# A fused two-block model: the first block's projections in three one-pass products, another order of the experts' slots, the result stored in parts

## The diff under test

The first block's w_in and w_out products are made as in the layers: ScalarE copies each unit of 1024 columns rounded into a unit buffer, VectorE writes the rest, and TensorE makes three one-pass products. 32 units pass through the four buffers, and the layers' counts start at 32. The rows are split too, the first eight blocks one at a time, so that ak's products start at the first block; the turned y is split by ScalarE and then VectorE. Both tiles of rg take their four units from the buffers in turn. Since the unit buffers lie in `moe_ring`, the experts' slots are ordered `wide`, the ring's pairs, `moe_ring`, `turned_and_rows`, and `moe_ring` is loaded after w_out's products. w_out's parts come in the order of their use. A ring slot is given back when its second unit's first product runs. At the end of each layer the second tile is added in two halves of 512 columns, and the result is stored in three parts: tile 0, and each half of tile 1.

```diff
@@ -59,6 +59,11 @@
 assert len(POS_ADA) == ADA_SLOTS
 POS_WOUT = _pos
 POS_LAYER = POS_WOUT + 4
+FIRST_UNIT = {name: 4 * i for i, (name, _) in enumerate(IN_PIECES)}
+FIRST_UNIT["out"] = 4 * len(IN_PIECES)
+FIRST_UNITS = FIRST_UNIT["out"] + KT
+FIRST_SLOT = [POS_IN[name, half] for name, _ in IN_PIECES for half in range(2)] + list(range(POS_WOUT, POS_LAYER))
+OUT_ORDER = list(range(4, KT)) + list(range(4))
 BIG = 8
 BIG_SLOT = 2 * SLOT
 EXPERT_SLOTS = 12
@@ -289,19 +294,19 @@
 
         def ring_pair(m):
 
-            return (POS_LAYER + 2 * (m - 3)) % R
+            return (POS_LAYER + 2 * (m - 1)) % R
 
         def big(i, *dims):
 
             m = i % BIG
-            if m < 3:
-                v = moe_ring[:, m, :]
-            elif m == 6:
+            if m == 0:
                 v = wide.rearrange("p a n -> p (a n)")
-            elif m == 7:
+            elif m < 4:
+                v = ring[:, ring_pair(m):ring_pair(m) + 2, :].rearrange("p a n -> p (a n)")
+            elif m < 7:
+                v = moe_ring[:, m - 4, :]
+            else:
                 v = turned_and_rows
-            else:
-                v = ring[:, ring_pair(m):ring_pair(m) + 2, :].rearrange("p a n -> p (a n)")
             return v.rearrange("p (a b) -> p a b", a=dims[0])
 
 
...
@@ -419,6 +424,10 @@
             v = units[:, part, u % UNIT_BUFFERS, 0:n]
             return v.rearrange("p (k n) -> p k n", k=dims[0]) if len(dims) == 2 else v
 
+        def first_part(n):
+
+            return slot(FIRST_SLOT[n // 2], SLOT)[:, (n % 2) * UNIT:(n % 2 + 1) * UNIT]
+
         def half_slot(u, width):
 
...
@@ -435,7 +444,7 @@
                 if pos >= R:
                     sp.wait_ge(S["slot_used"], before + (pos - R + 1))
                 if POS_LAYER <= pos < POS_LAYER + R:
-                    sp.wait_ge(S["big_used"], BIG + MOE_SLOTS - 4 + (pos - POS_LAYER) // 2)
+                    sp.wait_ge(S["big_used"], BIG + MOE_SLOTS - 6 + (pos - POS_LAYER) // 2)
                 n = 1
                 for s in src.shape[1:]:
                     n *= s
@@ -482,14 +491,16 @@
                         i += 1
                 small_fills(name)
             for i in range(4):
-                fill(POS_WOUT + i, w_out[:, 2 * i:2 * i + 2, :])
+                fill(POS_WOUT + i, w_out[:, OUT_ORDER[2 * i]:OUT_ORDER[2 * i] + 2, :])
 
             def big_fill(i, src, before):
 
-                if 3 <= i < 6:
-                    sp.wait_ge(S["slot_used"], POS_LAYER - R + 2 * (i - 3) + 2)
-                elif i == 6:
+                if i == 0:
                     sp.wait_ge(S["x_mid"], 1)
+                elif i < 4:
+                    sp.wait_ge(S["slot_used"], POS_LAYER - R + 2 * (i - 1) + 2)
+                elif i == 4:
+                    sp.wait_ge(S["mixed"], NT)
                 elif i == 7:
                     sp.wait_ge(S["logits"], 1)
                     sp.wait_ge(S["hn_split"], 1)
@@ -561,9 +572,13 @@
                 rows_of("w_ple_gate_2", POS_LAYER + OFF_PLE, KT)
 
             sp.wait_ge(S["gain_full"], 16 * (LAYERS + 1))
+            sp.wait_ge(S["x_layer"], NT * LAYERS + 1)
+            sp.dma_start(out[0, 0:P, :], x[:, 0, :]).then_inc(S["stored"], 16)
+            sp.wait_ge(S["x_half"], LAYERS)
+            sp.dma_start(out[0, P:TOK, 0:512], x[:, 1, 0:512]).then_inc(S["stored"], 16)
             sp.wait_ge(S["x_layer"], NT * (LAYERS + 1))
-            sp.dma_start(out[0].rearrange("(t p) d -> p t d", p=P), x[:, :, :]).then_inc(S["stored"], 16)
-            sp.wait_ge(S["stored"], 16)
+            sp.dma_start(out[0, P:TOK, 512:D], x[:, 1, 512:D]).then_inc(S["stored"], 16)
+            sp.wait_ge(S["stored"], 48)
 
 
...
@@ -649,6 +664,15 @@
             def two_banks(b):
                 return PS[:, b:b + 2, :].rearrange("p b n -> p (b n)")
 
+            def first_hi(*ns):
+
+                for n in ns:
+                    pos = FIRST_SLOT[n // 2]
+                    if n % 2 == 0:
+                        act.wait_ge(S[f"slot{pos % R}_full"], 16 * (pos // R + 1))
+                    if n >= UNIT_BUFFERS:
+                        act.wait_ge(S["unit_used"], n - UNIT_BUFFERS + 1)
+                    activation(unit(0, n), first_part(n), ACT.Copy).then_inc(S["unit_hi"], 1)
 
             act.wait_ge(S["c_full"], 16)
             activation(c_tanh, c_col, ACT.Tanh, scale=0.5).then_inc(S["c_tanh"], 1)
@@ -660,15 +684,21 @@
             act.wait_ge(S["lg_abs"], 1)
             activation(lg_a, lg_a, ACT.Exp, scale=-1.0)
             activation(lg_a, lg_a, ACT.Ln, bias=1.0).then_inc(S["lg_ln"], 1)
+            first_hi(0)
             act.wait_ge(S["mod_cols"], 1)
-            for k in (0, 1, 4, 5):
+            for k in range(KT):
                 last = activation(hT[:, k, :], PS[:, k // 2, (k % 2) * TOK:(k % 2) * TOK + TOK], ACT.Identity,
                                   scale=scale_m[:, k:k + 1], bias=shift_m[:, k:k + 1])
-            last.then_inc(S["h_pre"], 1)
-
+                if k % 2 == 0:
+                    last = activation(hT_split[:, 0, k, :], hT[:, k, :], ACT.Copy)
+                last.then_inc(S["h_rows"], 1)
+                if k % 2 == 1 and k < 6:
+                    first_hi(k // 2 + 1)
+            first_hi(4, 5)
             for h in range(RET_H):
                 act.wait_ge(S["decay_arg"], h + 1)
                 activation(decay[:, h, :], decay[:, h, :], ACT.Exp).then_inc(S["decay"], 1)
+            first_hi(6, 7)
             act.wait_ge(S["piece_done"], 1)
             activation(akT.rearrange("p a n -> p (a n)"), two_banks(4), ACT.Copy).then_inc(S["cols_copied"], 1)
...
@@ -696,27 +727,42 @@
                 activation(rg_tanh[:, t, :], PS[:, 4 + t, :], ACT.Tanh, scale=0.5).then_inc(S["rg_tanh"], 1)
 
             att_exp(0)
+            first_hi(15)
             att_exp(1)
             for h in range(ATT_H):
                 att_copy(h)
                 if h + 2 < ATT_H:
                     att_exp(h + 2)
+                if h < 2:
+                    first_hi(16 + 2 * h, 17 + 2 * h)
+                if h == 5:
+                    first_hi(20, 21, 22, 23)
                 if h == 1:
                     act.wait_ge(S["piece_done"], 4)
                     activation(qkT.rearrange("p a n -> p (a n)"), two_banks(0), ACT.Copy).then_inc(S["cols_copied"], 1)
                 if h == 6:
                     gate_tanh(0)
+
+            def y_hi(bank, k):
+                activation(hT_split[:, 0, k:k + 2, :].rearrange("p k n -> p (k n)"), PS[:, bank, :], ACT.Copy).then_inc(
+                    S["h_rows"], 1)
+
+            first_hi(24, 25, 26)
             act.wait_ge(S["first_T"], 3)
-            activation(hT[:, 4:6, :].rearrange("p k n -> p (k n)"), PS[:, 6, :], ACT.Copy).then_inc(S["first_hT"], 1)
+            y_hi(6, 4)
+            y_hi(7, 6)
+            first_hi(27)
             gate_tanh(1)
+            first_hi(28, 29, 30, 31)
             act.wait_ge(S["first_T"], 4)
-            activation(hT[:, 0:2, :].rearrange("p k n -> p (k n)"), PS[:, 4, :], ACT.Copy).then_inc(S["first_hT"], 1)
+            y_hi(4, 0)
+            y_hi(5, 2)
 
             unread = lambda t: scores[:, 2 * t:2 * t + 2, :].rearrange("p a n -> p (a n)")
             for t in range(NT):
                 act.wait_ge(S["mixed"], t + 1)
                 square_sum(two_banks(2 * t), t, ms_post, unread(t))
-                act.wait_ge(S["x_mid"], t + 1)
+                act.wait_ge(S["x_mid"], t + 2)
                 if t == 0:
                     program.dma_start(w_router, a["w_router"][0].rearrange("(p k) e -> p k e", k=KT)).then_inc(
...
@@ -984,10 +1030,22 @@
             dve.run(V.tensor_copy, g_pre, PS[:, 5, 0:KT])
             stt(by_k(scale_m), ada_col[:, 2:4, :, 0], 1.0, by_k(g_pre), ALU.add, ALU.mult).then_inc(S["mod_cols"], 1)
             dve.wait_ge(S["first_T"], 1)
-            for k in (2, 3, 6, 7):
-                last = ts(hT[:, k, :], PS[:, k // 2, (k % 2) * TOK:(k % 2) * TOK + TOK], scale_m[:, k:k + 1],
-                          shift_m[:, k:k + 1], ALU.mult, ALU.add)
-            last.then_inc(S["h_pre"], 1)
+
+            def first_lo(*ns):
+
+                for n in ns:
+                    dve.wait_ge(S["unit_hi"], n + 1)
+                    tt(unit(1, n), first_part(n), unit(0, n).bitcast(F32), ALU.subtract).then_inc(S["unit_split"], 1)
+
+            for k in range(KT):
+                dve.wait_ge(S["h_rows"], k + 1)
+                if k % 2 == 1:
+                    dve.run(V.tensor_copy, hT_split[:, 0, k, :], hT[:, k, :])
+                tt(hT_split[:, 1, k, :], hT[:, k, :], hT_split[:, 0, k, :].bitcast(F32), ALU.subtract).then_inc(
+                    S["first_hT"], 1)
+                if k % 2 == 0:
+                    first_lo(k // 2)
+            first_lo(4, 5)
             dve.wait_ge(S["lg_ln"], 1)
             tt(lg, lg_m, lg_a, ALU.subtract)
...
@@ -1060,16 +1127,26 @@
             dve.wait_ge(S["att_av"], ATT_H)
```

(164 more changed lines are left out.)

7 lines of the change are left out of this document (1 added, 6 removed).

## What the kernel has to compute

```python
def first_block(x, c, w_ada, b_ada, ..., w_in, ..., w_out, w_router, w_gate_e, w_up_e, w_down_e):
    mod = silu(c) @ w_ada + b_ada              # 1024 x 6144
    shift_m, scale_m, gate_m, shift_f, scale_f, gate_f = split(mod, 6)
    h = rmsnorm(x) * (1 + scale_m) + shift_m
    rq, rk, rv, rg, aq, ak, av = split(h @ w_in)      # 1024 x 3072
    y = concat(silu(rg) * groupnorm(retention(rq, rk, rv)), dilated_attention(aq, ak, av))
    x = x + gate_m * rmsnorm(y @ w_out)               # 1024 x 1024
    h = rmsnorm(x) * (1 + scale_f) + shift_f
    return x + gate_f * rmsnorm(experts(h))

def experts(h):                     # each of 16 experts takes its top 32 tokens
    affinity = softmax(h @ w_router)
    gates, idx = top_k(affinity.T, 32)
    xe = h[idx]
    ye = (silu(xe @ w_gate_e) * (xe @ w_up_e)) @ w_down_e    # 1024 x 2048, 2048 x 1024
    ye = ye * gates                 # and added back to their tokens

# end of each of the two layers of the second block
gate = sigmoid(rmsnorm(x) @ w_ple_gate)
x = x + gate * (p @ w_ple)
```

## Where the time went without the edit

| what | value |
| --- | --- |
| median of 3 runs | 2433.71 us |
| the profiled execution: its time, its span | 2425.53 us, 2423.7 us |
| mean granted TensorE clock | 0.897 |
| TensorE busy | 1936.1 us (80%) |
| VectorE busy, ScalarE busy | 925.5 us (38%), 657.0 us (27%) |
| read from memory | 656.60 MB, 272 GB/s over the span |
| first product of w_in (ak) | 33.8 us |
| w_out's products end | 208.8 us |
| first product of an expert | 252.8 us |
| last product of an expert | 1168.2 us |
| granted clock, 180 to 200, 220 to 240, 240 to 250 us | 0.95, 0.50, 0.82 |

### One profiled run, no edit

One profiled execution on the slowest core, in us unless ns is written; L12 is line 12 of the kernel. 1 busy time (PEld: TensorE's weight loads), 2 busy tenths in 40 slices (PEclk: granted clock), 3 DMA queues, 4 the chain that ended last, 5 costly groups with the idle time before them and its releaser, 6 DMA issues.

```text
span 2423.7 us, 33681 instructions
## 1 busy us (share of the span) xinstructions
PE 1936.1 (80%) x12491; PEld 1347.2 (56%) x12491; DVE 925.5 (38%) x1302; ACT 657.0 (27%) x921; POOL 40.3 (2%) x68
## 2 busy tenths in 40 slices
PE   6986756555555556665799999899989999989998
PEld 4544311111111111111699877799969988778996
DVE  1234000000000000000466676666656666766665
ACT  2111100000000000000444455444354445544443
POOL 0000000000000000000100000000000000000000
PEclk8997877878787788778999999999999999999999
DMA  9694799999999999999655553455535565334561
GB/s 366 200 384 167 324 428 429 427 428 428 428 428 428 428 429 428 429 428 429 224 183 193 198 159 122 138 168 179 198 109 181 196 213 174 122 127 156 169 208 53
DMA packets 174662, 660.83 MB, mean 273 GB/s; under 512 B 10019, under 2 KB 108108, under 8 KB 143572
## 3 DMA queue, kind: packets, MB, share of 16 engines
q1 hardware_dynamic: 171820, 654.12, 69.6%
q10 hardware_dynamic: 2376, 3.03, 0.6%
q0 software_dynamic: 352, 2.11, 0.2%
HBM read 656.60 MB, written 2.64 MB: 272 GB/s over the span
## 4 chain that ended last, share of the span: by engine, by line
issue 78%; PE 15%; DVE 2%; DMA 1%; PEld 1%; POOL 1%; POOLq 0%; PEldq 0%; ACT 0%; ACTq 0%; DVEq 0%
PE PS L1762 12%; DMA ring<-in_w_ada 1%; PEld PS L1512 1%; DVE arena L200 1%; DVE units L200 1%; PE PS L1512 1%; PE PS L1521 1%; PE PS L1472 1%; POOL arena L589 0%; PEldq L1532 0%; PE PS L1551 0%; DMA mod_rows<-wide 0%; POOLq L588 0%; POOLq L613 0%; DVE x L200 0%
## 5 line engine op out<-in xcount | busy, mean ns | idle before, releaser
L1762 PE MATMUL PS<-hT_split,units 128*128 128x256 f32 x4416 | 553.9, 286 | 9.8 <-DVE hT_split L200 8.1
L1762 PEld LDWEIGHTS PS<-hT_split,units 128*128 128x128 f32 x4416 | 547.0, 194 | 20.2 <-DVE hT_split L200 10.8
L200 DVE TENSOR_TENSOR units<-ring,units 128x1024 fp32r<-128x1024 f32 (+2 forms) x384 | 466.5, 1215 | 185.7 <-ACT units L200 157.1
L200 ACT ACTIVATE units<-ring 128x1024 fp32r<-128x1024 f32 (+2 forms) x384 | 404.2, 1053 | 465.6 <-PE PS L1762 444.3
L200 DVE SCALAR_TENSOR_TENSOR arena<-arena,PS 128x512 f32<-128x512 f32 (+1 forms) x52 | 41.1, 791 | 810.7 <-ACT arena L200 498.8
L200 ACT ACTIVATE arena<-PS 32x256 f32<-32x256 f32 (+4 forms) x135 | 66.8, 495 | 983.9 <-PE PS L1732 329.9
L1762 PE MATMUL PS<-units,hT_split 128*128 128x512 f32 (+2 forms) x1248 | 292.4, 394 | 13.3 <-DVE hT_split L200 9.0
L1762 PEld LDWEIGHTS PS<-units,hT_split 128*128 128x128 f32 x1248 | 237.0, 194 | 60.7 <-DVE hT_split L200 9.8
L1762 PE MATMUL PS<-units,hid_split 128*128 128x512 f32 x1056 | 255.7, 392 | 0.0
L1724 PE MATMUL PS<-ring,arena 128*32 128x512 f32 x768 | 135.8, 845 | 97.9 <-DMA ring<-in_w_gate_e 50.3
L1762 PEld LDWEIGHTS PS<-units,hid_split 128*128 128x128 f32 x1056 | 192.8, 189 | 37.0 <-issue 0.9
(11 more groups left out here) (210 smaller groups left out, 1248.7 us busy)
## 6 DMA issues: line engine op xcount, KB each, us to landing
ring<-in_ffn_wi SPq DMA_DIRECT2D x88, 1024.0 KB, 5.4
moe_ring<-in_w_gate_e SPq DMA_DIRECT2D x24, 2048.0 KB, 36.1
ring<-in_w_gate_e SPq DMA_DIRECT2D x24, 2048.0 KB, 35.7
ring<-in_w_up_e SPq DMA_DIRECT2D x24, 2048.0 KB, 36.2
moe_ring<-in_w_down_e SPq DMA_DIRECT2D x24, 2048.0 KB, 35.6
ring<-in_w_down_e SPq DMA_DIRECT2D x24, 2048.0 KB, 36.5
moe_ring<-in_w_up_e SPq DMA_DIRECT2D x24, 2048.0 KB, 36.1
ring<-in_ffn_wo SPq DMA_DIRECT2D x44, 1024.0 KB, 4.9
```

Source lines behind the costliest of these rows:

```text
L200: return instruction(*args, **kwargs)
L1762: passes = [mm(out, lhs[i], rhs[j], start=start and i + j == 0, stop=stop and i == 1, **flags) for i, j in ((0, 0), (0, 1), (1, 0))]
```

## Forecast, written ahead of the run

TensorE's float32 products and a few chains were taken to bound the first block, weight transfers the experts. 16 us there, 3 at the end and about 1 in the first layer made 20: 2414 us, range 2403 to 2425.

## Timing with the edit

The edit hardly moved the run time (-0.27%).

The kernel after takes 2428.25 us, the median of 20 runs (2422.74 to 2438.28), the kernel before in the same comparison 2437.11 us (20 runs, 2429.75 to 2440.91). The ratio is 0.9973 with a 95% interval of 0.9963 to 0.9982: 6.6 us faster (0.0027 x 2437), where 20 were forecast. The timed runs of the kernel after fall in two groups, twelve from 2422.74 to 2428.60 us and eight from 2433.18 to 2438.28.

The account below looks back on a forecast made before the run.

Parts of the forecast that it names:

- Faster products: First block: three one-pass products replace each float32 product, 0.44 to 0.375 us and 0.875 to about 0.66, saving 23 us.
- So four buffers should cover it: First block: splitting a unit (ScalarE 1.06, VectorE 1.23 us) stays hidden under 2.6 to 3 us of passes.
- The last gate products hidden behind GpSimd's root: First block: these products (3.5 us) end under VectorE's 6.55 us wait for GpSimd's root, so their saving is lost.
- 1.5 us of the last output products lie under the norm: End of the first block's output products: about 1.5 us of the saving is lost under the norm.
- 2 us more for the turned y's second half: Ahead of the output products: the turned y waits for splits of both kinds, losing about 2 us more.
- The slots' order costs nothing: Ahead of the experts: 6 MB load behind the output product, 15 us that fit before the experts; no gain, no loss.
- 4 us from the end: Layers: a quarter of the last store and earlier half sums save 3 us, plus about 1 us in the first layer.
- The rival that was named: First block: splits exposed, 2.3 us a unit for 16 of 32 units, 37 us, giving 2451 us; slower had chance 0.03.
- The sum of 16 us for the first block: First block: what was forecast to be left of the products' 23 us after the losses around root, norm and turned y.

## Review

### Why the prediction was wrong

The measured outcome in a sentence: the change gains 6.6 us and not 20, because the first block's faster products are held up once, for 12 us, by a split that waits for a late transfer. Two runs show it. With the whole change and the two splits put behind the first two heads' scores in the two engines' programs, the ratio to the kernel before was 0.9937 in place of 0.9973, 8.8 us, and the experts ended 9.2 us earlier in the trace. With the whole change and the store that slowed the transfer issued behind the attention instead, the ratio was 0.993 (0.9903 to 0.9957) and the experts ended 14.7 us earlier (the last combining product at 1160.86 us instead of 1175.53).

Where the 6.6 us come from is less sure. The new end of the layers alone had a ratio of 0.9969, the first block's part with the new order of slots alone 0.9987. But in the traces the first block with the new products is not earlier: its last products end at 213.0 and 213.7 us, with the old ones at 208.8 to 211.2, and the experts end 1.7 to 5.5 us later. So the traces show 3.0 us won at the end and 1.1 between the layers, and at least 1.7 lost ahead of them. The rest of the timed gain would have to lie in the layers, whose length differed by up to 9.5 us from trace to trace; its cause stays open.

- **Faster products (forecast 0.375 and 0.66 us for three passes, 23 us in all): right, a little high.** The kernel after has 0.376 us for 256 columns (12.03 us for 32) and 0.70 for 512 (11.17 us for 16). By these the sum is 6 and 14 us (80 x 0.175), 20 in place of 23.
- **"So four buffers should cover it": the step that failed.** It weighed 2.3 us of splitting a unit against 2.6 to 3 us of passes, and as rates that held: in aq and av TensorE waited 0.82 us at most. But a split is also a place in ScalarE's and VectorE's order, with a wait for its ring slot. Before, only TensorE waited for the slots, and at the point of use. Now unit 14's split stood ahead of the first head's exponential and scores; its slot, issued at 60.27 us, landed 23.9 us later, ScalarE stood 14.29 us, and TensorE's wait ahead of the first head's attention weights grew from 3.68 to 15.95 us. The late landing was there before the change too: in the trace of the kernel before the same part took 22.8 us, and nothing waited.
- **The last gate products hidden behind GpSimd's root (3.5 us lost): right in kind.** TensorE's wait ahead of the turned y was 0.55 us before and 6.37 after. It was made longer by the same fault: the row of w_ada that starts the chain to the root, and the sums over the heads, stood on VectorE behind splits of rg's units. With the row put ahead of them as well the wait was still 4.01 us, and 1.8 us were won in the trace; the sums still started 3.3 us after their products had ended.
- **1.5 us of the last output products lie under the norm: right.** TensorE's wait behind them was 0.80 us before and 2.23 after.
- **2 us more for the turned y's second half: right.** The wait there went from 0.78 to 3.12 us.
- **The slots' order costs nothing: right.** The kernel before with the new order alone had a ratio of 0.9998 (0.9988 to 1.0008), with the queue idle before the experts started.
- **4 us from the end: right in the traces, low by the timed runs.** 3.0 us after the last tanh and 1.1 between the layers; the end alone was timed at 7.6 us (4.9 to 10.5).
- **The rival that was named, half of the units exposed at 2.3 us each: not what came.** Nothing was exposed unit by unit. One wait of 12 us on one transfer was.
- **The sum of 16 us for the first block: not reached without the long wait either.** Against the three traces with the old first block the experts end 3.7 to 6.6 us earlier with the two splits moved, and 9.1 to 12.0 earlier with the store moved. The products were rated 3 us too high, and the chain ahead of the turned y lost more than was put down for it; the rest was not followed.

With the two splits and the w_ada row moved the kernel had 0.9927 (0.9906 to 0.9948), 17.8 us faster (12.7 to 22.9), close to the 20 us forecast. But that closeness is in part luck: in its trace the experts end 5.4 to 8.3 us earlier than in the three with the old first block, where the forecast had 16, and the end was timed at 7.6 us where it had 4. The two halves of the change, timed alone, gain 7.6 and 3.2 us, and together 6.6; the intervals allow that (4.4 to 9.0 for the whole), and more can't be said from them.

### What to carry to other kernels

When work moves from the engine that uses a transfer to one that prepares it, the wait for the transfer moves too, and to wherever the instruction stands in that engine's order. So do not compare rates alone: for each new instruction with a wait, ask when its input lands and what urgent work is written behind it, and place it after the work that is needed first. A transfer that lands late without harm in the old trace (22.8 us to landing here) is the one to look at before a change that makes anything wait for it earlier.

### What the runs showed of the hardware

A store of 1.5 MB whose source has 8 rows (one for each of 8 partitions, each read 128 times) slowed the transfers beside it. In the kernel after it moved 1.22 MB from 58 to 86 us in 31.8% of the 16 engines' time, 8.6 GB/s for each engine that it held (1.22 MB / (0.318 x 16 x 28 us)); the loads on the other queue moved 4.39 MB in 41.1%, 23.8 GB/s. From 76 to 80 us the DMA share was 0.52 at 121 GB/s; with the store moved it was 0.02 there, as the loads had ended. A part of 1 MB of w_in took 23.9 us beside it, and 6.3 (the median of two) without it.

The store is slow by itself too. In the kernel where it was issued behind the attention, it ran alone from 160 to 180 us: it moved 1.03 MB in 45.0% of the 16 engines' time, that is the time of 7.2 engines, at 7.2 GB/s for each (1.03 MB / (0.45 x 16 x 20 us)).

The Trainium skill, "DMA: Bandwidth & Descriptors", section "Why a DMA increments its semaphore by 16 and not by 1", says that a transfer is spread over the largest number of engines, up to 16, that divides the slowest dimension of both sides; for the 8 rows here that makes 8, an estimate by that rule. The 7.2 engines' time of the store alone, and the DMA share of the kernel after, 0.50 from 84 to 88 us and 0.46 from 88 to 92, fit eight busy engines; which ones they were was not looked at. If it is so, a load spread over all 16 is done only when the share of it on the eight busy ones is, which would explain the long landings; that is argued, not shown.
